# The last two steps of a mixture-of-experts kernel: where the residual is added, and how the last weights are awaited

### What is the reference?

```python
def rms_norm(x, g):
    xf = x.astype(jnp.float32)
    y = xf * lax.rsqrt(jnp.mean(xf * xf, axis=-1, keepdims=True) + NORM_EPS)
    return (y * g.astype(jnp.float32)).astype(x.dtype)
...
    def run_block(args):            # one expert e on its tokens
        tok, g, e = args
        xb = xf[tok]
        hgu = xb @ w_gu[e] + b_gu[e]
        glu, lin = jnp.split(hgu, 2, axis=-1)
        glu = jnp.minimum(glu, SWIGLU_LIMIT)
        lin = jnp.clip(lin, -SWIGLU_LIMIT, SWIGLU_LIMIT)
        act = glu * jax.nn.sigmoid(SWIGLU_ALPHA * glu) * (lin + 1.0)
        y = act @ w_down[e] + b_down[e]
        return y.astype(jnp.float32) * g[:, None]
...
        x = x + moe_ffn(rms_norm(x, norm_ffn[l]), w_router[l], b_router[l], w_gate_up[l],
                        b_gate_up[l], w_down[l], b_down[l])
    return rms_norm(x, norm_final)
```

### Which lines change?

- The last two steps leave the loop's code and have their own (`last_steps`). The spreads of the last two experts and the residual `xs` are summed in banks 4 to 7, one bank for each tile and half of the columns: an identity matmul in float32 puts `xs` there (`residual`), then come two matmuls with `start=False` (`sum_spread`). VectorE adds nothing for these two experts.
- The four identity matmuls stand at four places between the units of weights.
- The activations and the gates of the last expert get buffers of their own.
- The last 2 MB of w_down are loaded as four transfers, each with a semaphore, and TensorE waits for each ahead of its two matmuls.
- ScalarE squares each half from its bank. The mean of the first half and the epsilon go in as the bias of the root, the sum of the second half with the scale 1/1024.
- VectorE scales each half from its bank, and each half is stored by a transfer of its own (four of 256 KB for two of 512 KB).
- The load of ScalarE's table for the root stands ahead of the last copy of y.

```diff
@@ -236,6 +236,9 @@
         pickg = scr[:, 4736:4992].rearrange("p (a s) -> p a s", a=TT)
         xg = scr[:, 5120:5632]
         bias_raw = scr[:, 3584:5120]
+        last_actT = glu
+        squares = scr[:, 2048:3072]
+        last_comb = scr[:, 0:T]
 
         same = scr[:, 2048:2304].rearrange("p (a k e) -> p a k e", a=TT, k=TOP_K)
         gfin = hT[:, 0:4, :].rearrange("p k t -> p (k t)")
@@ -380,6 +386,13 @@
                 sp.dma_start(to, w_down[0, e, HALF * q:HALF * q + HALF, :]
                              .rearrange("(p j) n -> p (j n)", j=4)).then_inc(arrived, 16)
 
+            def load_last_down(b, m, e):
+
+                to, _, _ = expert_unit(b, m)
+                rows = w_down[0, e, HALF:D, :].rearrange("(p j) n -> p j n", j=4)
+                for r in range(4):
+                    sp.dma_start(to[:, D * r:D * r + D], rows[:, r, :]).then_inc(last_in[r], 16)
+
             def await_place(b, m):
 
                 if isinstance(b, int) and m < 8:
@@ -463,7 +476,10 @@
                         if first and m == 9:
                             continue
                         await_place(b, m)
-                        load_down(b, m, (STEPS * b + j) % E, q)
+                        if last and j == STEPS - 1 and q == 1:
+                            load_last_down(b, m, (STEPS * b + j) % E)
+                        else:
+                            load_down(b, m, (STEPS * b + j) % E, q)
 
             steps(0, True, False)
             sp.wait_ge(route_ready, 1)
@@ -476,9 +492,11 @@
                          .rearrange("p a d -> p (a d)")).then_inc(final_gain_in, 16)
             steps(middle + 1, False, True)
             for a in range(TT):
-                sp.wait_ge(xn_ready, 4 + a)
-                sp.dma_start(out[0, P * a:P * a + P, :], xn[:, a, :]).then_inc(out_done, 16)
-            sp.wait_ge(out_done, 16 * TT)
+                for h in range(2):
+                    sp.wait_ge(out_ready, 2 * a + h + 1)
+                    sp.dma_start(out[0, P * a:P * a + P, HALF * h:HALF * h + HALF],
+                                 xn[:, a, HALF * h:HALF * h + HALF]).then_inc(out_done, 16)
+            sp.wait_ge(out_done, 16 * 2 * TT)
 
 
         @block.tensor
@@ -936,9 +954,104 @@
                         ins.then_inc(expert_used, 1)
                         if q == 0 and nxt2:
                             gather_turn(i + 2)
-                        if q == 1 and not nxt:
-                            pe.wait_ge(added, 2 * i - 1)
-                            spread(i - 1, 1, (j - 1) % 2)
+
+            def turn_act(i):
+
+                pe.wait_ge(act_ready, i + 1)
+                pe.wait_ge(actT_ready, i)
+                for r in range(4):
+                    ins = pe.transpose(bank[3][:, r * P:r * P + P], act[:, r:HALF:4], ident)
+                ins.then_inc(actT_full, 1)
+
+            def turn_comb(i):
+
+                pe.wait_ge(pickg_ready, i + 1)
+                pe.wait_ge(comb_ready, i)
+                for a in range(TT):
+                    ins = pe.transpose(bank[5][:, a * P:a * P + P], pickg[:, a, :], ident)
+                ins.then_inc(comb_full, 1)
+
+            def down_half(b, m, to, by, q, waits=None):
+
+                w, arrived, count = expert_unit(b, m)
+                if waits is None:
+                    pe.wait_ge(arrived, count)
+                w = w.rearrange("p (j n) -> p j n", j=4)
+                for r in range(4):
+                    if waits is not None:
+                        pe.wait_ge(waits[r], 16)
+                    for h in range(2):
+                        ins = pe.matmul(to[SLOTS * h:SLOTS * h + SLOTS, :],
+                                        by[:, P * r + SLOTS * q:P * r + SLOTS * q + SLOTS],
+                                        w[:, r, HALF * h:HALF * h + HALF],
+                                        start=False, stop=(q == 1 and r == 3))
+                ins.then_inc(expert_used, 1)
+
+            def sum_spread(a, by, y, last):
+
+                for h in range(2):
+                    rows = slice(SLOTS * h, SLOTS * h + SLOTS)
+                    ins = pe.matmul(bank[4 + 2 * a + h][:, :], by[rows, a * P:a * P + P],
+                                    y[rows, :], start=False, stop=last)
+                    if last:
+                        ins.then_inc(sum_full, 1)
+
+            def residual(a, h):
+
+                pe.matmul(bank[4 + 2 * a + h][:, :], ident, xs[:, a, HALF * h:HALF * h + HALF],
+                          start=True, stop=False)
+
+            def last_steps(b, j, i):
+
+                turn_act(i)
+                turn_comb(i)
+                pe.wait_ge(y_ready, i)
+                pe.wait_ge(added, 2 * i - 2)
+                spread(i - 1, 0, (j - 1) % 2)
+                pe.wait_ge(esel_ready, i + 2)
+                for b2 in range(2):
+                    pe.matmul(bank[b2][:, :], esel[:, (j + 1) % 4, :], bgu[b2], start=True, stop=False)
+                pe.wait_ge(xe_ready, i + 2)
+                for q in range(4):
+                    w, arrived, count = expert_unit(b, 6 * j + 4 + q)
+                    pe.wait_ge(arrived, count)
+                    w = w.rearrange("p (j n) -> p j n", j=2)
+                    for r in range(2):
+                        for k in range(4):
+                            ins = pe.matmul(
+                                bank[k // 2][SLOTS * (k % 2):SLOTS * (k % 2) + SLOTS, :],
+                                xe[:, (j + 1) % 2, 2 * (q % 2) + r, q // 2, :], w[:, r, HALF * k:HALF * k + HALF],
+                                start=False, stop=(q == 3 and r == 1))
+                    ins.then_inc(expert_used, 1)
+                    if q == 0:
+                        turn_comb(i + 1)
+                    if q == 1:
+                        pe.wait_ge(added, 2 * i - 1)
+                        spread(i - 1, 1, (j - 1) % 2)
+                        residual(0, 0)
+                    if q == 2:
+                        pe.wait_ge(comb_ready, i + 2)
+                        residual(0, 1)
+                pe.wait_ge(added, 2 * i)
+                residual(1, 0)
+                pe.matmul(bank[2][:, :], esel[:, j % 4, :], bdn, start=True, stop=False)
+                pe.wait_ge(actT_ready, i + 1)
+                down_half(b, 6 * j + 8, bank[2], actT, 0)
+                turn_act(i + 1)
+                residual(1, 1)
+                down_half(b, 6 * j + 9, bank[2], actT, 1)
+                pe.matmul(bank[0][:, :], esel[:, (j + 1) % 4, :], bdn, start=True, stop=False)
+                pe.wait_ge(comb_ready, i + 1)
+                pe.wait_ge(y_ready, i + 1)
+                sum_spread(0, comb[:, j % 2, :], yb, False)
+                pe.wait_ge(actT_ready, i + 2)
+                down_half(b, 6 * j + 14, bank[0], last_actT, 0)
+                down_half(b, 6 * j + 15, bank[0], last_actT, 1, last_in)
+                sum_spread(1, comb[:, j % 2, :], yb, False)
+                pe.wait_ge(comb_ready, i + 2)
+                pe.wait_ge(y_ready, i + 2)
+                for a in range(TT):
+                    sum_spread(a, last_comb, xg, True)
 
             pe.wait_ge(bias_ready, 1)
             pe.wait_ge(xn_ready, 3)
@@ -953,13 +1066,9 @@
                 for j in range(STEPS):
                     step(b, j, STEPS * b + j, "second", True, True, True)
             b = middle + 1
-            for j in range(STEPS):
-                step(b, j, STEPS * b + j, "second", True, j < STEPS - 1, j < STEPS - 2)
-            n = STEPS * b + STEPS
-            pe.wait_ge(y_ready, n)
-            spread(n - 1, 0, 1, 0, xg)
-            pe.wait_ge(added, 2 * n - 2)
-            spread(n - 1, 1, 1, 6, xg)
+            for j in range(STEPS - 2):
+                step(b, j, STEPS * b + j, "second", True, True, True)
+            last_steps(b, STEPS - 2, STEPS * b + STEPS - 2)
 
 
         @block.scalar
@@ -1235,15 +1344,41 @@
                 for j in range(STEPS):
                     step(b, j, STEPS * b + j, True, True, True, True)
             b = middle + 1
-            for j in range(STEPS):
-                step(b, j, STEPS * b + j, True, True, j < STEPS - 1, j < STEPS - 2)
+            for j in range(STEPS - 2):
+                step(b, j, STEPS * b + j, True, True, True, True)
+
+            def turned_act(i, to):
+                act_e.wait_ge(actT_full, i + 1)
+                act_e.activation(to, bank[3][:, :], ACT.Copy).then_inc(actT_ready, 1)
+
+            def turned_comb(i, to):
+                act_e.wait_ge(comb_full, i + 1)
+                act_e.activation(to, bank[5][:, 0:T], ACT.Copy).then_inc(comb_ready, 1)
+
+            i = STEPS * b + STEPS - 2
+            act_e.wait_ge(expert_used, 6 * i + 4)
+            turned_act(i, actT)
+            turned_comb(i, comb[:, 0, :])
+            turned_comb(i + 1, last_comb)
+            act_e.wait_ge(glu_ready, i + 2)
+            act_e.activation(sig, glu, ACT.Sigmoid, scale=ALPHA).then_inc(sig_ready, 1)
```

(55 more changed lines are left out.)

### What does the profiler show before the change?

How to read it: one execution, slowest core, us unless ns; L and a number is a source line. 1 busy time by engine, 2 the same in 40 slices (tenths; PEclk the granted TensorE clock), 3 DMA queues, 4 the chain that set the end, 5 groups by cost and what they waited for, 6 DMA issues and landing times.

```text
span 1254.7 us, 15204 instructions
## 1 busy us (share of the span) xinstructions
PE 1212.2 (97%) x6150; PEld 591.8 (47%) x6150; DVE 426.5 (34%) x777; ACT 290.4 (23%) x475; POOL 20.4 (2%) x27
## 2 busy tenths in 40 slices
PE   8999999999999999999999999999999999999996
PEld 8989998988533333333333333333333333333332
DVE  6656557655322222222222223222222222222223
ACT  6796464554310000100100001000100000000002
POOL 1011002000000000000000000000000000000000
PEclk9999999999999999999999999999999999999999
DMA  9453445865798999999999999999999999999995
GB/s 337 169 186 125 150 177 201 299 262 202 294 431 354 427 427 427 427 428 429 427 428 430 429 427 427 431 428 427 429 430 427 428 430 429 427 427 431 427 426 217
DMA packets 56312, 455.98 MB, mean 363 GB/s; under 512 B 5072, under 2 KB 9552, under 8 KB 31696
## 3 DMA queue, kind: packets, MB, share of 16 engines
q1 hardware_dynamic: 56272, 455.41, 88.1%
HBM read 453.30 MB, written 1.05 MB: 362 GB/s over the span
## 4 chain that ended last, share of the span: by engine, by line
PE 72%; DMA 24%; DVE 2%; ACT 1%; issue 0%; SPq 0%; DVEq 0%; ACTq 0%
PE bank L906 25%; DMA ring<-in_w_gate_up 22%; PE bank L932 13%; PE bank L502 6%; PE bank L504 6%; PE bank L503 6%; PE bank L850 3%; PE bank L867 3%; PE bank L860 1%; DMA ring<-in_w_down 1%; PE bank L879 1%; PE bank L896 1%; PE bank L922 1%; DVE ring_split L1314 1%; PE bank L763 0%
## 5 line engine op out<-in xcount | busy, mean ns | idle before, releaser
L906 PE MATMUL bank<-ring,scr 128*64 128x512 f32 x2048 | 457.1, 596 | 22.1 <-DMA ring<-in_w_gate_up 20.6
L906 PEld LDWEIGHTS bank<-ring,scr 128*64 128x64 f32 x2048 | 139.8, 137 | 320.2 <-issue 261.8
L932 PE MATMUL bank<-ring,scr 128*64 128x512 f32 x992 | 226.5, 598 | 2.1 <-DMA ring<-in_w_down 2.0
L1685 DVE TENSOR_TENSOR xs<-bank,xs 128x512 f32<-128x512 f32 x128 | 82.3, 685 | 358.5 <-PE bank L867 358.4
L1217 ACT ACTIVATE scr<-scr 128x512 f32<-128x512 f32 x32 | 20.2, 630 | 561.4 <-DVE scr L1708 561.4
L932 PEld LDWEIGHTS bank<-ring,scr 128*64 128x64 f32 x992 | 65.9, 136 | 121.1 <-issue 114.6
L1314 DVE TENSOR_TENSOR ring_split<-ring,ring_split 128x1024 fp32r<-128x1024 f32 x88 | 106.2, 1221 | 47.4 <-ACT ring_split L986 46.5
L986 ACT ACTIVATE ring_split<-ring 128x1024 fp32r<-128x1024 f32 x88 | 92.2, 1060 | 67.9 <-PE bank L504 61.6
L1708 DVE TENSOR_SCALAR scr<-bank 128x512 f32<-128x512 f32 x32 | 22.1, 691 | 222.6 <-PE bank L906 222.6
L502 PE MATMUL bank<-hT_split,ring_split 128*128 128x256 f32 x320 | 91.1, 285 | 0.3
L503 PE MATMUL bank<-xn_split,ring_split 128*128 128x256 f32 x320 | 90.2, 282 | 0.0
(11 more groups left out here) (244 smaller groups left out, 1014.0 us busy)
## 6 DMA issues: line engine op xcount, KB each, us to landing
ring<-in_w_gate_up SPq DMA_DIRECT2D x128, 2048.0 KB, 30.0
ring<-in_w_down SPq DMA_DIRECT2D x62, 2048.0 KB, 32.5
ring<-in_w_in SPq DMA_DIRECT2D x9, 2048.0 KB, 8.3
ring<-in_w_mem_kv SPq DMA_DIRECT2D x4, 2048.0 KB, 8.3
ring<-in_w_out SPq DMA_DIRECT2D x2, 2048.0 KB, 8.8
ring<-in_w_mem_q SPq DMA_DIRECT2D x2, 2048.0 KB, 8.1
ring<-in_w_mem_o SPq DMA_DIRECT2D x2, 2048.0 KB, 7.9
ring<-in_w_in SPq DMA_DIRECT2D x4, 512.0 KB, 7.3
```

Of the source, the lines that this page charges most:

```text
L906: ins = pe.matmul(bank[k // 2][SLOTS * (k % 2):SLOTS * (k % 2) + SLOTS, :], xe[:, (j + 1) % 2, 2 * (q % 2) + r, q // 2, :], w[:, r, HALF * ...
L932: ins = pe.matmul(bank[2][SLOTS * h:SLOTS * h + SLOTS, :], actT[:, P * r + SLOTS * q:P * r + SLOTS * q + SLOTS], w[:, r, HALF * h:HALF * h ...
L1685: ins = dve.tensor_tensor(part, bank[b + h][:, :], part, ALU.add)
```

### What were the times without the change?

| | |
|---|---|
| time, median of 3 runs (lowest, highest) | 1257.45 us (1256.85, 1257.73) |
| the profiled execution: its time | 1256.44 us |
| the profiled execution: its span | 1254.7 us |
| PE (TensorE) busy | 1212.2 us, 97% |
| DMA engines busy on the main queue, moved | 88.1%, 455.41 MB |
| granted TensorE clock, share of full speed | 0.997 |
| chain that ended last, by engine | PE 72%, DMA 24%, DVE (VectorE) 2%, ACT (ScalarE) 1% |
| ScalarE copy of y, 128x512 from a bank, mean | 598 ns |
| store of a tile of the output, 512 KB, from issue to landing | 2.6 us |

### What was expected?

The prediction took the kernel, where the change acts, to be bound first by the weight stream, then by a serial tail. Gains of 0.6 + 1.6 + 0.5 = 2.7 us gave 1254.8 us, range 1253.6 to 1256.5.

### What happened to the run time?

The kernel needs nearly the same time, 0.19% less.

The changed kernel takes 1255.4 us (median of 20 runs, 1254.11 to 1260.22), the kernel before 1257.7 us (20 runs, 1255.89 to 1261.08). The ratio is 0.9981, with a 95% interval from 0.9975 to 0.9987: about 2.4 us faster, between 1.6 and 3.1 us.

The account below looks back on a forecast made before the run.

Parts of the forecast that it names:

- 0.6 us up to the end of the last down matmul: Last weights: awaiting each quarter alone, TensorE needn't stop for the whole landing; down matmuls end near 1242.5 against 1243.06.
- 1.6 us in the tail behind it: From the last down matmul's end: copy, spreads, squares, roots, reciprocal and scalings take 7.0 us together, against 8.6 us before.
- 0.5 us in the last store: At the kernel's end: the last store is 256 KB instead of 512 KB, a gain of about 0.5 us.
- fit in the waits: TensorE among the last weight loads: four identity matmuls, about 0.9 us each, fit, with some 0.2 us delay at 1229.67.
- The rival named for a slower kernel: TensorE: identity matmuls find no wait, 3.6 us delay in all, early pieces worth nothing, about 1258.9 us; chance of slower 0.05.
- four additions removed: Serial tail, VectorE: the four additions into xs go, part of the 3.81 us group.

### Why was the prediction right in its sum and wrong in one of its steps?

The prediction was 1254.8 us (1253.6 to 1256.5), faster by over 0.2% at 0.57 and within 0.2% at 0.38. The time is 1255.4 us and the gain 0.19% (0.13% to 0.25%), so by its middle value in the second, less likely class. The forecast was made of three terms: 0.6 us up to the end of the last down matmul, 1.6 us in the tail behind it, 0.5 us in the last store, together 2.7 us. The traces show -0.05 + 1.85 + 0.60 = 2.4 us. That the sum is near is in part luck: the first term was lost whole, and the other two came out 0.25 and 0.1 us larger than said. All stretches are taken from a common start, the second unit of w_gate_up of the last expert.

**The main cause.** The kernel is faster because the serial tail behind the last down matmul is shorter: 6.82 us instead of 8.67 us up to the end of VectorE's work, 1.85 us. Before, six additions of 0.64 us stood in VectorE's queue behind the last down matmul, four of them ahead of the first square, and the last spread waited 0.53 us for banks that VectorE was still reading; the first square started 3.69 us behind the down matmuls. Now the last two experts and the residual are summed in banks, ScalarE squares straight from the banks, and the first square starts after 2.02 us. With VectorE adding the residual again, squares and scalings reading from SBUF and no identity matmuls, this stretch took 7.86 us in the better of two orders of VectorE's work. So 0.81 us of the 1.85 come with the joint sum of the two experts, the work by halves and the earlier load of ScalarE's table, and 1.04 us with the residual's move to TensorE. No run took the first three apart; for the table load an estimate from the rows is 0.2 us, as in its old place ScalarE would be through with it 2.23 us behind the down matmuls. TensorE paid 0.76 us for the residual's move ahead of the tail, so that it gave 0.3 us on balance. The whole 2.4 us by what gave them, from the traces: joint sum, halves and table load 0.8, the smaller last store 0.6, turning early 0.4, four pieces 0.3, the residual's move 0.3.

**The step that failed: the identity matmuls "fit in the waits" with 0.2 us of delay, and the down matmuls "end near 1242.5", a gain of 0.6 us.** From the common start the last down matmul ended 0.05 us later than before (32.94 us against 32.89). Three numbers make that up:

- The pieces gain about 0.3 us: with the last 2 MB as one transfer this stretch took 33.27 us instead of 32.94, and the last expert's down matmuls took 7.02 us, with the identity matmuls or without, against 7.32 before. So not stopping for the whole landing could give 0.30 us and not the 0.6 of the prediction: before, their second half started 3.74 us behind the first (1235.67 to 1239.41) and took 3.58 us, where half of 7.02 us is 3.51.
- Turning activations and gates early, during a wait, gains 0.42 us: from the start of the second down unit of the last but one expert to the start of the first unit of the last expert it is 5.58 us, with the identity matmuls or without, and was 6.00 before. The prediction had nothing for it. It takes 0.92 us of transposes out of this place, but TensorE now waits 0.45 us there for ScalarE's copy of y. This gain is read from rows and no run took it apart; without the four pieces TensorE would only wait longer for the last landing.
- The identity matmuls cost 0.77 us, where the prediction had 0.2: with them left out, and the residual missing from the output, the stretch took 32.17 us instead of 32.94.

The third was mis-sized. The prediction set 3.6 us of identity matmuls against two waits of 1.25 and 1.15 us, and its 0.2 us doesn't follow from these. Two more waits, 0.18 and 0.90 us, stood in the trace. The sum over the whole stretch comes out: from the common start to the second down unit of the last but one expert the kernel before took 19.57 us, with 15.81 us of matmuls (from start to start: four units of 3.58, a spread of 1.06, a bias of 0.43), so 3.76 us were free. The changed kernel put about 3.94 us of identity matmuls and 0.58 us of early transposes there, 4.52 us, and took 0.77 us longer. The price of one was low too: it was read off the spread's row as 0.9 us, but between two units of 64-column weights it is 1.06 us from its start to the next unit's start (1215.74 to 1216.80), and the second of two in a row costs 0.86 us. And the delays add up: once TensorE is behind the weights, it starts the next unit late too. That four fifths of the 3.9 us vanish in waits is right; that next to nothing would be left over isn't. The Trainium skill, TensorEngine Tiling (Array Packing), Key Properties, says that a change of tiling mode drains TensorE. The 0.2 us between 1.06 and 0.86 us agree with that, as the units are matmuls of 64 columns and the identity matmul is one of 128, and so does the fourth, which follows transposes of 128 columns and took 0.96 us; but no run here kept the mode and changed nothing else.

The rival named for a slower kernel, 0.9 us of delay for each identity matmul, came true only where it was made to: with each of them done twice, the second ones cost 3.43 us in all and the time was 1258.5 us.

**The tail: predicted 1.6 us, measured 1.85 us.** Right in kind: no additions, four squares one behind the other, roots, and scaling by halves. The prediction spoke of four additions removed; all six of the group went, but its sum doesn't use their number. It had 1.9 us up to the first square, 3.5 for squares and roots, 0.2 for the reciprocal and 1.4 for the last scalings; the rows give 2.02, 3.21, 0.18 and 1.41 us, so squares and roots were put too high. From the first square to the end of VectorE's work little changed, 4.80 us against 4.98 us.

**The store: predicted 0.5 us, measured 0.60 us.** The prediction gave no working for it. From the end of VectorE's work to the end of the span it is 2.44 us with a last store of 256 KB and 3.04 us with one of 512 KB; with one store for each tile put back, alone, it was 3.06 us. The Trainium skill, DMA: Bandwidth & Descriptors, Anatomy of one DMA, gives for the transfers of another issuing path a fixed 2.0 us and a size term of bytes over 436 GB/s. An estimate from its size term is 0.6 us for 256 KB less, which agrees with the trace. Both terms together would be an estimate of 2.6 us for 256 KB, and on SyncE's queue it was 2.1 us from issue to landing.

### What carries over to other kernels?

Price work put "into the waits" of a stream by the whole run of waits up to the end, not wait by wait: here 3.76 us were free, 4.52 us of matmuls and transposes were put there, and the 0.77 us left over ate what the four pieces and the early turning had won; behind that each further matmul was paid in full, 0.86 us each. In a tail where every engine waits for another, count what stands in the queue ahead of the first dependent instruction; there a better place for one small instruction (0.47 us here) was worth more than the residual's move to TensorE (0.3 us). Look also for waits that the change itself brings: TensorE's 0.45 us for the copy of y might go if that spread stood behind the next unit of matmuls, which no run here tried. And when single executions scatter by more than the effect, take the same instruction ahead of the change as zero in every trace.

### What did the runs show that was not expected?

- The profiled spans differ by 1.4 us and the medians by 2.3 us, since the weight stream stands up to 4 us apart between executions ahead of every identity matmul: the second unit of w_gate_up of the last expert started at 1209.99 us in one trace and at 1213.95 us in another. Where the code of a stretch is the same, the traces agree within 0.01 us: 32.94 and 32.93 us from that unit to the end of the last down matmul, and from there to the end of VectorE's work 6.82, 6.83, 6.83, 6.82 and 6.83 us.
- With VectorE adding the residual, a root that needs one small result from VectorE waited 0.58 us for it behind additions of another tile, and from the common start the kernel ended 0.49 us later (43.03 us against 42.54 us) than with that result formed ahead of the last addition.
